# Mixer steps reordered, and differential attention with one turning and one value product per head

### What does this kernel compute?

```python
def parallel_mixer(h, ...):      # w_in gives seven 512-wide parts; names as in the kernel
    conv  = part0 * conv3(part1 * part2)
    hgrn  = rms_norm(recurrence(q=part3, f=part4, v=part5)) * silu(part6)
    return concat(conv, hgrn) @ w_out

def diff_attend(q, k, v, lam, scale):
    s = jnp.einsum('bqhmd,bkhmd->bhmqk', q, k).astype(jnp.float32) * scale
    p = jax.nn.softmax(s, axis=-1)
    a = (p[:, :, 0] - lam * p[:, :, 1]).astype(v.dtype)
    return jnp.einsum('bhqk,bkhv->bqhv', a, v)      # 4 heads, v is 128 wide
```

### What does the change do?

In the mixer the ninth level's scores move ahead of the four rounds, the memory's rows are turned in round 1 and not in round 0, DVE merges scores before it splits the second half of a weight part, the recurrence values and the turning of their normed rows move into the last weight part, and the output product takes the recurrence half first. In differential attention the unit becomes a head: two score products, one maximum over both banks, two exponentials (the second written back to its PSUM bank), one DVE step that mixes the second into the first, then one turning, one value product, one output step. The conditioning products come after every second head.

```diff
 def conditioning_steps(l):
-    return {4 * i + 3: step for i, step in enumerate(todo + [(l, 4), (l, 5)])}
+    return {2 * i + 1: step for i, step in enumerate(todo + [(l, 4), (l, 5)])}
 ...
+PAIR_BANKS = [("S0", "S1"), ("G0", "G1")]
 ...
 # TensorE, mixer
     for n, part in enumerate([6, 1, 2, 0]):
+        if n == 1:
+            turn_normed("mem", 0)
+        level_scores(2 * n)
         conditioning(0, n)
-        if n == 0:
-            for t in range(TT):
-                turn_normed("mem", t)
-        level_scores(2 * n)
+        if n == 1:
+            turn_normed("mem", 1)
         level_scores(2 * n + 1)
         turn_conditioning(0, n)
-        gemm_t_split(("mix", part), (rows_hi, rows_lo), ...)
-    level_scores(len(LEVELS))
+        gemm_t_split(("mix", part), (rows_hi, rows_lo), ..., between=hgrn_steps if part == 0 else None)
 ...
 # TensorE, differential attention
+            def scores(n):
+                t, h = todo[n]
+                keys = 512 if t >= 2 else TOK
+                banks = [use(bank, k.pair_mixed, l, t, h) for bank in PAIR_BANKS[n % 2]]
+                for j in range(2):
+                    rows = slice(64 * j, 64 * j + 64)
+                    mm = nc.tensor.matmul(banks[j][:, 0:keys], k.qt[rows, h, P * t:P * t + P], k.kt[rows, h, 0:keys],
+                                          start=True, stop=True)
+                mm.then_inc(k.scores_done.sem, k.scores_done.step("diff", l, t, h))
+            def turn(n):
+                t, h = todo[n]
+                wait(k.pair_mixed, l, t, h)
+                transposes(("p", "diff", l, t, h), [k.pair_probs[:, n % 2, P * c:P * c + P] for c in range(4 if t >= 2 else 2)],
+                           (k.probs_turned, "diff", l, t, h))
+            scores(0)
+            for n in range(len(todo) + 1):
+                if n + 1 < len(todo):
+                    scores(n + 1)
+                if n >= 1:
+                    values(n - 1)
+                if n < len(todo):
+                    turn(n)
+                if n in conditioning_steps(l):
+                    conditioning(*conditioning_steps(l)[n])
 ...
 # ScalarE, differential attention: both exponentials of a head
+                for j in range(2):
+                    wait(k.max_ready, "diff", l, t, h, j)
+                    at = 2 * (n % 2) + j
+                    bank = k.banks[PAIR_BANKS[n % 2][j]][:, 0:keys]
+                    ins = activate(k.pair_probs[:, n % 2, 0:keys] if j == 0 else bank, bank, ACT.Exp, ...)
 ...
 # VectorE, mixer
-    for t in range(TT):
-        ht_out("mem", t, P * t, col("mem_norm", 0, 8))
+    take_scores(len(LEVELS))
     half_low(("mix", 6, "s0"))
     for n in range(0, len(LEVELS), 2):
-        half_low(("mix", (6, 1, 2, 0)[n // 2], "s1"))
         take_scores(n)
         take_scores(n + 1)
+        half_low(("mix", (6, 1, 2, 0)[n // 2], "s1"))
 ...
 # VectorE, differential attention
+                then(v.tensor_reduce(nmax, k.psum[:, first:first + 2, 0:keys], X_AXIS, ALU.max, negate=True))
+                for j in range(2):
+                    v.tensor_scalar(nmax[:, j:j + 1], nmax[:, j:j + 1], k.q_rstd[...], None, ALU.mult)
 ...
+                then(v.reciprocal(rs, k.psums[:, at:at + 2]))
+                then(v.tensor_scalar(k.pair_ratio, rs[:, 1:2], k.neg_lam, k.psums[:, at:at + 1], ALU.mult, ALU.mult))
+                v.scalar_tensor_tensor(out=k.pair_probs[:, n % 2, 0:keys], in0=k.banks[PAIR_BANKS[n % 2][1]][:, 0:keys],
+                                       scalar=k.pair_ratio, in1=k.pair_probs[:, n % 2, 0:keys], op0=ALU.mult, op1=ALU.add)
 ...
+                pair_max(0)
+                for n in range(len(pairs) + 1):
+                    if n + 1 < len(pairs):
+                        pair_max(n + 1)
+                    if n >= 1:
+                        pair_out(n - 1)
+                    if n < len(pairs):
+                        pair_mix(n)
```

More of the change, by code:

```diff
@@ L198, in conditioning_steps, with head_pairs @@
     todo = [(l + 1, n) for n in range(4)] if l + 1 < LAYERS else []
-    return {4 * i + 3: step for i, step in enumerate(todo + [(l, 4), (l, 5)])}
+    return {2 * i + 1: step for i, step in enumerate(todo + [(l, 4), (l, 5)])}
+def head_pairs(l):
+    return [(t, h) for t in tiles_of(l, "q") for h in range(UNITS // 2)]
 def attention_units(l):
@@ L327, in load_program @@
         if key[0] == "out" and key[2:] == (0, "s0"):
-            sp.wait_ge(k.pv_done.sem, k.pv_done.at("diff", key[1], 3, UNITS - 1))
+            sp.wait_ge(k.pv_done.sem, k.pv_done.at("diff", key[1], 3, UNITS // 2 - 1))
             load_gate_bias(key[1])
@@ L415, in gemm_split, with gemm_t_split @@
                     middle()
-    def gemm_t_split(key, rhs, reader):
+    def gemm_t_split(key, rhs, reader, between=None):
         banks = [split_bank(*reader, pair) for pair in range(2)]
@@ L435, in gemm_t_split @@
                     mm.then_inc(k.gemm_done.sem, k.gemm_done.step(*key, pair))
-            if part == 0:
-                mm.then_inc(k.gemm_done.sem, k.gemm_done.step("first", *key))
+                if (part, pair) == (0, 1):
+                    mm.then_inc(k.gemm_done.sem, k.gemm_done.step("first", *key))
+                if between is not None:
+                    between(part, pair)
     def gemm_first(l, key):
@@ L523, in conditioning @@
         wt = weights(("ada", l, n), KT_D, 512)
-        bank = k.bank_of["ada", l, n] = (split_bank if l == 0 and n < 4 else gemm_bank)(k.ada_rows_ready, l, n)
+        if l == 0 and n < 4:
+            bank = split_bank(k.ada_rows_ready, l, n)
+        else:
+            bank = use("O1", k.ada_rows_ready, l, n)
+        k.bank_of["ada", l, n] = bank
         for c in range(2):
@@ L558, in level_scores @@
             wait(k.kk_ready)
+            wait(k.mix_read, 3, 1)
         if size == 128:
@@ L593, in tensor_program, with hgrn_values @@
             mm.then_inc(k.gemm_done.sem, k.gemm_done.step("first", "mix", 5))
+            level_scores(len(LEVELS))
+    def hgrn_values():
+        wait(k.scores_taken, len(LEVELS) - 1, 1)
+        wait(k.mix_read, 5, 1)
+        for t in range(TT):
+            bank = k.bank_of["hgrn out", t] = use("S%d" % t, k.hgrn_normed, t)
+            for h in range(HEADS1):
+                out = bank[:, P * h:P * h + P]
+                if t == 1:
+                    nc.tensor.matmul(out, k.far_scores[:, P * h:P * h + P], k.v[:, 0, P * h:P * h + P], start=True, stop=False)
+                at = P * (2 * h + t)
+                mm = nc.tensor.matmul(out, k.near_scores[:, at:at + P], k.v[:, t, P * h:P * h + P], start=(t == 0), stop=True)
+            mm.then_inc(k.pv_done.sem, k.pv_done.step("hgrn", t))
@@ L594, in tensor_program, with hgrn_steps @@
+    def hgrn_steps(part, pair):
+        if (part, pair) == (0, 0):
+            hgrn_values()
+        if (part, pair) == (1, 0):
+            for t in range(TT):
+                wait(k.hgrn_normed, t)
+                transposes(("hgrn", t), [k.o[:, t, P * h:P * h + P] for h in range(HEADS1)], (k.yt_ready, t))
     wait(k.silu_c)
     for n, part in enumerate([6, 1, 2, 0]):
+        if n == 1:
+            turn_normed("mem", 0)
+        level_scores(2 * n)
         conditioning(0, n)
-        if n == 0:
-            for t in range(TT):
-                turn_normed("mem", t)
@@ L600, in tensor_program @@
-        level_scores(2 * n)
+        if n == 1:
+            turn_normed("mem", 1)
         level_scores(2 * n + 1)
         turn_conditioning(0, n)
-        gemm_t_split(("mix", part), (rows_hi, rows_lo), (k.mix_read, part) if part not in (2, 0) else (k.conv_read, part))
-    level_scores(len(LEVELS))
-    wait(k.scores_taken, len(LEVELS), 1)
-    wait(k.mix_read, 5, 1)
-    for t in range(TT):
[L609 to L616, removed]
@@ L619, in tensor_program @@
-    wait(k.conv_read, 0, 1)
-    wt = weights(("mixout", 0), KT_D, 512)
[L621 to L627, removed]
+        gemm_t_split(("mix", part), (rows_hi, rows_lo), (k.mix_read, part) if part not in (2, 0) else (k.conv_read, part),
+                     between=hgrn_steps if part == 0 else None)
@@ L628, in tensor_program @@
+    mixed = lambda c, t: (k.t_out[:, c] if c < KT_S else k.hgrn_out[:, c - KT_S])[:, P * t:P * t + P]
+    wt = weights(("mixout", 0), KT_D, 512)
     for t in range(TT):
         wait(k.yt_ready, t)
-        bank = k.bank_of["mixout", 0, t]
-        for c in halves_of_y[1]:
-            mm = nc.tensor.matmul(bank, k.t_out[:, c, P * t:P * t + P], wt[:, c, :], start=False, stop=(c == KT_D - 1))
+        bank = k.bank_of["mixout", 0, t] = gemm_bank(k.x_added, "mixout", 0, t)
+        for n, c in enumerate([4, 5, 6, 7, 0, 1, 2, 3]):
+            if n == 4:
+                wait(k.conv_read, 0, 1)
+            mm = nc.tensor.matmul(bank, mixed(c, t), wt[:, c, :], start=(n == 0), stop=(n == KT_D - 1))
@@ L633, in tensor_program @@
         mm.then_inc(k.gemm_done.sem, k.gemm_done.step("mixout", 0, t))
```

(160 more changed lines are left out.)

### Where does the old version spend its time?

One profiled execution on the slowest core, in us unless ns is written; L12 is line 12 of the kernel. 1 busy time (PEld: TensorE's weight loads), 2 busy tenths in 40 slices (PEclk: granted clock), 3 DMA queues, 4 the chain that ended last, 5 costly groups with the idle time before them and its releaser, 6 DMA issues.

```text
span 1825.7 us, 22310 instructions
## 1 busy us (share of the span) xinstructions
PE 1678.1 (92%) x8724; PEld 1243.2 (68%) x8724; DVE 830.1 (45%) x1513; ACT 616.6 (34%) x1045; POOL 504.3 (28%) x288
## 2 busy tenths in 40 slices
PE   7899988999998999999999998899989998899897
PEld 6785877343434776896668886577867785688676
DVE  6564644112124647205564333554576605443454
ACT  3431444100012236221552233542244522543452
POOL 0220000000003450133711344322335244635634
PEclk9999998999999999999999999999999998899999
DMA  7662546799993240122102225512325040142522
GB/s 251 235 218 86 170 153 249 312 411 395 410 403 117 93 138 1 37 71 72 69 3 91 69 93 184 204 51 74 108 82 185 24 125 32 70 139 92 208 83 91
DMA packets 90658, 269.22 MB, mean 147 GB/s; under 512 B 5568, under 2 KB 9920, under 8 KB 83904
## 3 DMA queue, kind: packets, MB, share of 16 engines
q1 hardware_dynamic: 90560, 267.86, 40.2%
HBM read 266.80 MB, written 1.05 MB: 147 GB/s over the span
## 4 chain that ended last, share of the span: by engine, by line
PE 76%; DVE 11%; ACT 4%; issue 4%; POOL 3%; DMA 1%; POOLq 0%; SPq 0%; ACTq 0%; DVEq 0%
PE bank L390 10%; PE bank L392 10%; PE bank L391 10%; PE bank L763 6%; PE bank L500 6%; PE bank L917 5%; PE bank L475 3%; PE bank L783 3%; PE bank L431 2%; PE bank L432 2%; PE bank L433 2%; PE bank L1011 2%; PE bank L738 2%; PE bank L1013 2%; PE bank L1012 2%
## 5 line engine op out<-in xcount | busy, mean ns | idle before, releaser
L390 PE MATMUL bank<-split_ring,h_hi 128*128 128x512 f32 (+2 forms) x896 | 346.0, 386 | 14.4 <-POOL split_ring L2407 8.5
L392 PE MATMUL bank<-split_ring,h_lo 128*128 128x512 f32 (+2 forms) x896 | 343.2, 383 | 0.0
L391 PE MATMUL bank<-split_ring,h_hi 128*128 128x512 f32 (+2 forms) x896 | 342.9, 383 | 0.0
L2407 POOL TENSOR_TENSOR split_ring<-weights_qt_kt,split_ring 128x2048 fp32r<-128x2048 f32 (+2 forms) x38 | 163.7, 4311 | 468.9 <-ACT split_ring L1057 448.5
L1057 ACT ACTIVATE split_ring<-weights_qt_kt 128x2048 fp32r<-128x2048 f32 (+2 forms) x86 | 159.6, 1857 | 173.0 <-DMA weights_qt_kt<-in_w_in 100.9
L390 PEld LDWEIGHTS bank<-split_ring,h_hi 128*128 128x128 f32 x896 | 170.1, 190 | 48.1 <-DVE h_lo L1590 6.0
L392 PEld LDWEIGHTS bank<-split_ring,h_lo 128*128 128x128 f32 x896 | 169.9, 190 | 31.5
L391 PEld LDWEIGHTS bank<-split_ring,h_hi 128*128 128x128 f32 x896 | 170.0, 190 | 31.2 <-issue 0.5
L2374 POOL TENSOR_TENSOR small<-small 128x1 f32<-128x1 f32 (+3 forms) x53 | 55.3, 1043 | 348.6 <-DVE small L1555 166.6
L1057 ACT ACTIVATE head_rows<-bank 128x512 f32<-128x512 f32 (+2 forms) x95 | 48.9, 528 | 291.7 <-PE bank L392 83.2
L500 PEld LDWEIGHTS bank<-const,probs 128*128 128x128 f32 x608 | 68.0, 144 | 108.1 <-ACT probs L1057 79.2
(11 more groups left out here) (304 smaller groups left out, 2868.6 us busy)
## 6 DMA issues: line engine op xcount, KB each, us to landing
weights_qt_kt<-in_w_in SPq DMA_DIRECT2D x72, 1024.0 KB, 5.1
weights_qt_kt<-in_w_up_flat SPq DMA_DIRECT2D x16, 2048.0 KB, 11.8
weights_qt_kt<-in_w_down_flat SPq DMA_DIRECT2D x16, 2048.0 KB, 11.4
weights_qt_kt<-in_w_gate_flat SPq DMA_DIRECT2D x16, 2048.0 KB, 8.9
weights_qt_kt<-in_w_ada SPq DMA_DIRECT2D x12, 2048.0 KB, 7.9
weights_qt_kt<-in_w_br SPq DMA_DIRECT2D x12, 1024.0 KB, 7.7
weights_qt_kt<-in_w_kv SPq DMA_DIRECT2D x8, 1024.0 KB, 5.0
weights_qt_kt<-in_w_out SPq DMA_DIRECT2D x8, 1024.0 KB, 5.1
```

The costliest lines, as they stand in the source:

```text
L390: nc.tensor.matmul(out, h_hi, w_hi[:, c, :], start=(kt == 0), stop=False)
L391: nc.tensor.matmul(out, h_hi, w_lo[:, c, :], start=False, stop=False)
L392: mm = nc.tensor.matmul(out, h_lo, w_hi[:, c, :], start=False, stop=(kt == KT_D - 1))
L2407: g.tensor_tensor(k.split_ring[:, slot, 0:n], k.pool6[:, slot * SLOT:slot * SLOT + n], k.split_ring[:, slot, HALF:HALF + n].bitcast(F32), ...
```

### What were the times without the change?

| | |
|---|---|
| median of 3 runs | 1826.4 us (1823.94 to 1830.63) |
| profiled execution: time / span | 1827.46 us / 1825.7 us |
| PE busy | 1678.1 us (92%) |
| DVE / ACT / POOL busy | 830.1 / 616.6 / 504.3 us |
| mean granted TensorE clock | 0.978 of full speed |
| chain that ended last | PE 76%, DVE 11%, ACT 4%, issue 4%, POOL 3%, DMA 1% |

### Faster or slower?

Change in run time: +1.2%.

| | before | after |
|---|---|---|
| median | 1828.1 us (1823.94 to 1830.63) | 1849.86 us (1846.35 to 1851.84) |
| ratio to before, 95% interval | | 1.0121 [1.0097, 1.0145] |
| profiled execution: time / span | 1827.46 / 1825.7 us | 1851.84 / 1850.0 us |
| mean granted TensorE clock | 0.978 | 0.957 |

The account below looks back on a forecast made before the run. It took PE as full in attention before, a ring of waits as setting the pace after, and the mixer's waits as on the chain. Attention 11 us lost, mixer 8 us won: 3 us slower, 1829.5 us, between 1815 and 1841.

Parts of the forecast that it names:

- The ring from one head's mixing to the next takes 5.2 us where a head takes 4.4 us now: Differential attention, 512 keys: the closed loop of waits takes 5.2 us, 0.8 us longer, on 16 heads: 13 us.
- All in all the attentions lose 11 us: Differential attention: 13 us lost at 512 keys, nearly level at 256 keys, 2 us back from gate waits and drain.
- Taking one turning and one product off PE leaves about 2.8 us of PE work in a head: Differential attention, 512 keys: PE, full before, sheds 1.66 us a head, leaving about 2.8 us.
- The conditioning products lie inside the ring: Differential attention: each conditioning product of 1.9 us lies inside the loop of waits that sets a head's pace.
- The mixer wins 8 us: Mixer: merging first takes back 4 and 3 us of PE waits, the output product about 1 us, all on the chain.
- The 5.0 us wait for the masked merge: Mixer: PE waits 5.0 us for the masked merge behind two weight splits; merging first should take back 4 us.
- the 5.5 us of later waits: Mixer, three later rounds: PE waits 5.5 us; merging first should take back 3 us.
- the gap in the output product: Mixer: the output product without its gap adds about 1 us to the gain.
- The strongest way to a slower time is a longer ring of 5.6 us and a weaker mixer, 1840 us: Attention loop takes 5.6 us and swallows conditioning products, mixer returns only 3 us: 1840 us; slower by over 0.5% had 0.32.

### Why was the prediction wrong?

The prediction was 1829.5 us, no change that counts. The kernel took 1849.9 us. **The main cause is TensorE's clock**: the new attention leaves PE idle for about 2 us in every head, the granted clock fell from 0.98 and 0.96 to 0.76 and 0.65 in the two attentions, and with that idle time filled by matmuls that nobody reads the same kernel took 1822.0 us. That is 27.8 us for the clock, more than the whole difference of 21.8 us to the kernel before.

Step by step. The "ring" is the loop of waits that sets the pace of a head: PE turns the mixed probabilities of one head and computes the scores of the next but one, VectorE takes their maximum, writes out the head before and mixes the next, and PE turns again.

- *The ring from one head's mixing to the next takes 5.2 us where a head takes 4.4 us now.* Right in mechanism and close in size: 4.97 us at the upper clock level in the changed kernel, 5.03 us with PE's idle time filled.
- *All in all the attentions lose 11 us.* **This is the term that failed.** It is right only for a clock that stays up: with the idle time filled, the attentions took 132.0 us against 121.7 us before, 10.3 us more, and that kernel is 9.0 us above the one with the mixer's order alone (1822.0 and 1813.0 us). In the kernel as it is they lost 37.8 us.
- *Taking one turning and one product off PE leaves about 2.8 us of PE work in a head.* The figure is right, 2.81 us in a head of 4.97 us, and what was not drawn from it is the step behind the failed term: a PE that idles over 40% of the head. The prediction never mentions the clock, and the sum took every PE duration from rows at the upper level. At the lower level turning and scores took 1.12 and 2.01 us for 0.66 and 1.08, the value product entered the ring with 2.02 us, and a head took 6.87 us.
- *The conditioning products lie inside the ring.* These are the matmuls that PE does after every second head. Right, and so their slowing at the lower level, up to 3.57 us for 1.90, lengthened the ring too.
- *The mixer wins 8 us.* Too small: alone it won 13.6 us by median (1813.0 beside 1826.65 us). The terms erred both ways. The 5.0 us wait for the masked merge was put at 4 us won and went whole; the 5.5 us of later waits were put at 3 us won, and 4.0 us of them were left; the gap in the output product, put at 1 us, was 1.6 us and went. What the sum did not have: two smaller waits, 1.3 us together, and the clock, which rose from 0.97 to 1.00 in this stretch and made PE's own work 3.0 us shorter. This larger gain hid a part of the loss.
- *The strongest way to a slower time is a longer ring of 5.6 us and a weaker mixer, 1840 us.* A longer time came, but with neither of the two: the ring at the upper level was shorter than that and the mixer stronger.

The Trainium skill tells of such a pattern in "TensorE: Matmul & The Clock Gate", section "A second HAM failure mode: psum-queue depth-cycling": in another kernel, which cycles through its PSUM banks in each iteration, PE idles briefly and often between groups of matmuls, and its clock moves back and forth between half and full rate. The trace agrees in the pattern: PE's gaps here were 2.0 us on average, and the clock moved between the two levels. Whether the order of the banks has a part in it, no run here shows.

A question of order remains beside the clock. Moving VectorE's output of a head behind the next mixing, where VectorE waits in any case, was worth 10.0 us with the clock held by filled idle time (1822.0 to 1812.0 us, the added matmuls shortened by 4.2 us in all) and 22.6 us in the changed kernel as it stands (1849.9 to 1827.2 us). In none of the runs is the pairing itself a gain over the mixer's order alone at 1813.0 us: at best, filled and with the output moved, the two are level.

### What carries over to other kernels?

Where PE work is removed from a loop whose pace another ring of waits sets, work out the new busy share of PE in that loop, and price the sum at both clock levels before believing it; the work that is left can take longer than the work that was there. To tell a clock loss from a dependency loss, fill PE's idle time with matmuls that nobody reads: if the kernel gets faster by doing more, it was the clock. In a ring across engines, put each step that the ring doesn't need into its engine's own wait; here 0.4 us a head was worth 10.0 us with the clock held and 22.6 us with the clock free to move.

### What did the runs show of the hardware?

- Gaps of PE of 2.0 us on average in layer 0 and 2.2 us in layer 1, one per head, went with a mean granted clock of 0.76 and 0.65 over 100.6 and 59.0 us. The longest, in the first head of each, were 2.9 and 3.7 us; later in layer 1 the clock fell from 1.00 to 0.50 with no gap above 2.2 us. With the gaps of layer 0 cut by filling to 0.5 us on average (6.9 us in 14) the clock was 1.00 there. In the kernel before, PE was busy for 84% of that attention, at 0.98.
- At the low clock the path itself changed: the value product joined the ring, and a head took 6.87 us for 4.97 us, with all of VectorE's steps as long as before.
- Between the two levels the time becomes unsteady. The kernel with the output moved and nothing filled spread over 20 us in ten executions; the filled one over 7 us in seven executions, and the filled one with the output moved over 4 us in four.
- One maximum over two banks, 128x1024 elements, took 1.23 us, where a maximum over 128x512 took 0.69 us.
